# Four stages of a four-layer decoder kernel changed: the end by token, the HGRN2 ends with the first MLP product, the pool layer, and layer 3's weight splits

**Trace summary.** The page is one execution under the profiler, slowest core; times in us unless marked ns, Lnnn a source line. Parts: engine busy times, 40 slices in busy tenths (PEclk is TensorE's granted clock), DMA queues, the critical chain, the costliest instruction groups (busy, mean ns, idle before and its releaser), DMA issues.

```text
span 1243.4 us, 17205 instructions
## 1 busy us (share of the span) xinstructions
PE 1189.7 (96%) x6867; PEld 1040.1 (84%) x6867; DVE 798.5 (64%) x808; ACT 672.9 (54%) x787; POOL 47.8 (4%) x40
## 2 busy tenths in 40 slices
PE   6999899999999999999997999999989989999997
PEld 5999898888888989888886788888779988788885
DVE  6687756655656555755556776556777766755653
ACT  5955556545454444554445555545785575545451
POOL 4000000000001001000001100000100001000000
PEclk8999999999999999999998999999989999999999
DMA  9443235654455435545545456456433324564620
GB/s 344 152 136 102 82 122 169 204 201 172 166 206 203 137 105 191 182 166 202 202 132 191 172 187 224 160 202 203 134 104 111 120 76 136 190 216 166 220 87 34
DMA packets 84584, 202.38 MB, mean 163 GB/s; under 512 B 3253, under 2 KB 5383, under 8 KB 84272
## 3 DMA queue, kind: packets, MB, share of 16 engines
q1 hardware_dynamic: 84496, 201.58, 47.4%
q0 software_dynamic: 32, 0.02, 0.0%
HBM read 200.52 MB, written 1.06 MB: 162 GB/s over the span
## 4 chain that ended last, share of the span: by engine, by line
PE 77%; DVE 10%; ACT 7%; issue 4%; DMA 2%; POOL 0%; SPq 0%; DVEq 0%; ACTq 0%; POOLq 0%
PE misc L576 8%; PE acc L608 8%; PE hb L576 8%; PE acc L610 8%; PE acc L609 8%; PE misc L577 4%; PE hb L577 4%; DVE wlo L1318 4%; PE hb L517 3%; PE hb L519 3%; PE hb L520 3%; ACT whi L974 2%; PE acc L706 2%; PE hb L533 2%; PE hb L534 2%
## 5 line engine op out<-in xcount | busy, mean ns | idle before, releaser
L1318 DVE TENSOR_TENSOR wlo<-raw,whi 128x2048 fp32r<-128x2048 f32 x186 | 426.8, 2325 | 175.7 <-ACT whi L974 175.7
L974 ACT ACTIVATE whi<-raw 128x2048 fp32r<-128x2048 f32 x186 | 347.6, 1905 | 107.8 <-PE acc L610 91.6
L608 PE MATMUL acc<-whi,arena_r 128*128 128x512 f32 x512 | 200.5, 392 | 0.0
L610 PE MATMUL acc<-whi,arena_r 128*128 128x512 f32 x512 | 199.7, 390 | 0.0
L609 PE MATMUL acc<-wlo,arena_r 128*128 128x512 f32 x512 | 199.4, 390 | 0.0
L576 PE MATMUL hb<-xhl,whi 128*128 128x512 f32 x512 | 184.7, 402 | 5.2 <-DVE arena L1732 2.9
L576 PE MATMUL misc<-xhl,whi 128*128 128x512 f32 x512 | 182.7, 399 | 3.8 <-DVE xT L1716 3.6
L577 PE MATMUL hb<-xhl,wlo 128*128 128x256 f32 x512 | 144.1, 281 | 0.0
L577 PE MATMUL misc<-xhl,wlo 128*128 128x256 f32 x512 | 143.7, 281 | 0.0
L576 PEld LDWEIGHTS hb<-xhl,whi 128*128 128x128 f32 x512 | 96.9, 189 | 31.5 <-DVE arena L1732 4.0
L576 PEld LDWEIGHTS misc<-xhl,whi 128*128 128x128 f32 x512 | 96.2, 188 | 28.6 <-DVE xT L1716 4.2
(11 more groups left out here) (242 smaller groups left out, 1847.8 us busy)
## 6 DMA issues: line engine op xcount, KB each, us to landing
raw<-in_mlp_w_dram SPq DMA_DIRECT2D x128, 1024.0 KB, 5.4
raw<-in_a_w_in_dram SPq DMA_DIRECT2D x32, 1024.0 KB, 5.4
raw<-in_b_w_qkv_dram SPq DMA_DIRECT2D x12, 1024.0 KB, 7.2
raw<-in_a_w_out_dram SPq DMA_DIRECT2D x8, 1024.0 KB, 5.1
raw<-in_b_w_out_dram SPq DMA_DIRECT2D x4, 1024.0 KB, 5.1
arena<-in_x_dram SPq DMA_DIRECT2D x1, 1024.0 KB, 5.2
arena<-in_decay_dram SPq DMA_DIRECT2D x1, 1024.0 KB, 10.9
arena<-bias_rows SPq DMA_DIRECT2D x1, 1024.0 KB, 5.7
```

The costliest lines, as they stand in the source:

```text
L608: pe.matmul(o, ys, h, start=first and kt == 0, stop=False, skip_group_check=True)
L610: mm = pe.matmul(o, yl, h, start=False, stop=last and kt == 3, skip_group_check=True)
L974: act.activation(whi[:, g % 2, u, 0:n], raw[:, g % 2, u, 0:n], ACT.Copy).then_inc(hi_done, 1)
L1318: dve.tensor_tensor(wlo[:, g % 2, u, 0:n], raw[:, g % 2, u, 0:n], whi[:, g % 2, u, 0:n].bitcast(F32), ALU.subtract).then_inc(lo_done, 1)
```

**Starting point.**

- time of the profiled execution: 1245.68 us
- its span in the trace: 1243.4 us
- TensorE busy: 1189.7 us (96%)
- VectorE busy: 798.5 us (64%)
- ScalarE busy: 672.9 us (54%)
- GpSimd busy: 47.8 us (4%)
- granted TensorE clock, mean: 0.988
- granted clock in 140 to 160, 660 to 680, 680 to 700, 920 to 940 us: 0.91, 0.92, 0.91, 0.83
- last layer's back transposes, in two groups of 8: 1.04 and 1.09 us

**Reference program.**

```python
def pool_mixer(h, w_group, scale):
    ...
    for g, w in enumerate(C_WINDOWS):          # 2, 4, 8, 16
        cg = cs[:, :, g]
        shifted = jnp.pad(cg, ((0, 0), (w, 0), (0, 0)))[:, :s]
        count = jnp.minimum(pos1, float(w))[None, :, None]
        pooled.append((cg - shifted) / count)
    pooled = jnp.stack(pooled, axis=2)
    mixed = jnp.einsum('bsgc,gcd->bsgd', pooled - hg, w_group.astype(jnp.float32))
    return (mixed.reshape(bsz, s, D_MODEL) * scale.astype(jnp.float32)).astype(h.dtype)

def reference(...):
    ...
    for i in range(DEPTH):
        h = rmsnorm(x, norm_mix[i])
        y = ...                                # hgrn2 (0, 3), attention (1), pool (2)
        x = x + y.astype(x.dtype)
        x = x + sqrelu_mlp(rmsnorm(x, norm_mlp[i]), mlp_w1[i], mlp_w2[i]).astype(x.dtype)
    return rmsnorm(x, norm_final)
```

**Change tried.**

- End: `x_plain` (the last layer's x, tokens in order) is put into the four accumulators by products with the identity before the down products, which add to it; the norm is then taken per token from squares summed along the free dimension, and the four output quarters are written separately. Back transposes, sums over partitions and last transposes are gone.
- HGRN2 ends: third and fourth parts of the head norm come earlier, the output product's first half starts in the other two banks, and the splits move. The MLP's first group does its high-weight products before its low-weight ones.
- Pool layer: the squares are summed straight into token columns by TensorE (weights: squares, moving: one column of ones); the counts are in the band, which now has a low part also, so a third product is added.
- Layer 3: one ScalarE and two VectorE splits stand earlier.

```diff
-        m = ((s <= t) & (s > t - w)) - np.minimum(t + 1, w) * (s == t)
+        m = ((s <= t) & (s > t - w)) / np.minimum(t + 1, w) - (s == t)
...
-        out_banks = [hb[0], hb[1], misc[0], misc[1]]
...
-        up_pairs = [hb_pair, misc_pair]
+        out_banks = [misc[0], misc[1], hb[0], hb[1]]
+        pool_banks = [out_banks[0], out_banks[1], acc[0], acc[1]]
+
+        def x_of(n):
+
+            return x_plain if n == 2 * DEPTH - 1 else xT
+
+        up_pairs = [misc_pair, hb_pair]
...
+                if layer == DEPTH - 1:
+                    sp.wait_ge(x_ready, 4 * (2 * layer + 2))
+                    sp.dma_start(final_gain, norm_final.rearrange("(a d) -> a d", a=1).to_broadcast([P, D]))\
+                        .then_inc(final_gain_in, 16)
...
+            def square_columns(n, c):
+
+                pe.wait_ge(sq_ready, 2 * n + c + 1)
+                for t in range(TT):
+                    for f in range(4 * c, 4 * c + 4):
+                        mm = pe.matmul(out_banks[0][:, t:t + 1], hn[:, f, t * P:(t + 1) * P], ones[:, 0:1],
+                                       start=c == 0 and t == 0 and f == 0, stop=c == 1 and t == 1 and f == KT - 1,
+                                       skip_group_check=True)
+                if c:
+                    mm.then_inc(ms_mm, 1)
...
+                def wide(f, kt):
+
+                    need_x(2 * layer + 1, kt)
+                    return pe.matmul(out_banks[f][:, :], w_k(whi, g, kt, f * P, (f + 1) * P), xhl[:, kt, :, :],
+                                     start=kt == 0, stop=False, skip_group_check=True)
+
+                def narrow(f, kt):
+
+                    return pe.matmul(out_banks[f][:, 0:SEQ], w_k(wlo, g, kt, f * P, (f + 1) * P), xh[:, kt, :],
+                                     start=False, stop=kt == KT - 1, skip_group_check=True)
...
                 if r_at is None:
                     for half in range(2):
+                        kts = range(4 * half, 4 * half + 4)
+                        pe.wait_ge(hi_done, lo_at + half + 1)
                         for f in range(4):
-                            if half == 0:
+                            if half == 0 and (f < 2 or layer != 2):
                                 pe.wait_ge(x_ready, 4 * (2 * layer + 1) + 1 + f)
-                            mm = tile(f, 4 * half, 4 * half + 4)
+                            for kt in kts:
+                                wide(f, kt)
+                        pe.wait_ge(lo_done, lo_at + half + 1)
+                        for f in range(4):
+                            for kt in kts:
+                                mm = narrow(f, kt)
                             if half and f % 2:
                                 mm.then_inc(bank_ready, 1)
...
+            def x_by_token(c, t):
+
+                for f in range(4):
+                    pe.matmul(acc[2 * c + t][:, f * P:(f + 1) * P], x_plain[:, 4 * c + f, t * P:(t + 1) * P], ident[:, :],
+                              start=f == 0, stop=False, skip_group_check=True)
...
                     also = {1: lambda: diagonal_products(0), 9: lambda: quad_outputs(0), 10: lambda: diagonal_products(1),
-                            12: lambda: (oms_step(0), oms_step(1)), 13: lambda: quad_outputs(1)}
+                            12: lambda: (quad_outputs(1), oms_step(0), oms_step(1)),
+                            14: lambda: (oms_step(2), oms_step(3))}
...
+                    out_half(0, 0)
+                    out_half(1, 0)
                     pe.wait_ge(bank_free, free_count(layer) + 12)
-                    out_half(0, 0)
-                    oms_step(2)
-                    oms_step(3)
-                    out_half(1, 0)
                     out_half(2, 0)
                     out_half(3, 0)
...
-                    ones_mm(n)
-                    token_column(n)
+                        square_columns(n, c)
                     for k in range(4):
                         pe.wait_ge(yl_done, 2 * (k // 2) + 2)
                         for i in range(2):
                             f = 2 * k + i
-                            o = out_banks[k][:, i * SEQ:(i + 1) * SEQ]
+                            o = pool_banks[k][:, i * SEQ:(i + 1) * SEQ]
                             for t in range(TT):
-                                for y in (yh, yl):
-                                    at = 1024 + k % 2 * 512 + t * SEQ
-                                    mm = pe.matmul(o, y[:, t, f * P:(f + 1) * P],
-                                                   whi[:, g0 % 2, k // 2, at:at + SEQ],
-                                                   start=t == 0 and y is yh, stop=t == 1 and y is yl)
+                                at = 1024 + k % 2 * 512 + t * SEQ
+                                bands = [w[:, g0 % 2, k // 2, at:at + SEQ] for w in (whi, wlo)]
+                                for y, band in ((yh, bands[0]), (yh, bands[1]), (yl, bands[0])):
+                                    mm = pe.matmul(o, y[:, t, f * P:(f + 1) * P], band,
+                                                   start=t == 0 and y is yh and band is bands[0],
+                                                   stop=t == 1 and y is yl)
                         mm.then_inc(pool_mm, 1)
...
                 mlp_up(layer, g, 2 * g)
                 ones_mm(n + 1)
+                if layer == DEPTH - 1:
+                    for c, t in ((0, 0), (0, 1), (1, 0)):
+                        x_by_token(c, t)
                 mlp_up(layer, g + 1, 2 * (g + 1), hl0 + 2)
-                mlp_down(layer, g + 2, 0, 2 * (g + 2), hl0, first=True)
+                if layer == DEPTH - 1:
+                    pe.wait_ge(rstd_ready, n + 2)
+                    x_by_token(1, 1)
+                mlp_down(layer, g + 2, 0, 2 * (g + 2), hl0, first=layer < DEPTH - 1)
...
-            n = 2 * DEPTH
-            for f in range(KT):
-                pe.wait_ge(sq_ready, 2 * n + f // 4 + 1)
-                if f == 0:
-                    pe.wait_ge(rstd_ready, n)
-                mm = pe.matmul(hb[0][:, 0:SEQ], ones[:, :], hn[:, f, :], start=f == 0, stop=f == KT - 1)
-            mm.then_inc(ms_mm, 1)
-
-
-            for t in range(TT):
-                for c in range(2):
-                    for f in range(4 * c, 4 * c + 4):
-                        pe.wait_ge(hn_done, 2 * t + c + 1)
-                        mm = pe.transpose(acc[2 * t + c][:, f % 4 * P:(f % 4 + 1) * P],
-                                          hn[:, f, t * P:(t + 1) * P], ident[:, :])
-                    mm.then_inc(out_mm, 1)
...
+                        elif layer == 3:
+                            split_unit(g0 + 4, 0)
...
                             o_rstd(1)
                         if quarter == 13:
+                            o_squares(2)
+                            o_squares(3)
                             o_hi(0)
                             o_hi(1)
+                        if quarter == 14:
+                            o_rstd(2)
+                            o_rstd(3)
+                    o_hi(2)
+                    split_unit(out0 + 1, 0)
                     gate_silu_a(3)
-                    o_squares(2)
-                    o_squares(3)
                     gate_silu_b()
-                    split_unit(out0 + 1, 0)
-                    o_rstd(2)
-                    o_rstd(3)
+                    o_hi(3)
                     split_unit(out0 + 1, 1)
-                    o_hi(2)
-                    o_hi(3)
                 elif layer % 3 == 1:
                     def softmax(h):
...
-                    act.wait_ge(col_ready, n // 2 + 1)
+                    act.wait_ge(ms_mm, n + 1)
+                    ch.did(act.activation(rcol[:, :], out_banks[0][:, 0:TT], ACT.Ln, scale=1.0 / D, bias=eps_col[:, :]))
+                    ch.settle()
+                    act.activation(rcol[:, :], rcol[:, :], ACT.Exp, scale=-0.5).then_inc(rstd_ready, 1)
+                    act.wait_ge(rstd_ready, n + 1)
                     for c in range(2):
                         for t in range(TT):
                             act.wait_ge(bank_ready, b0 + 2 * c + t + 1)
                             act.activation(yh[:, t, c * CH:(c + 1) * CH], acc[2 * c + t][:, :], ACT.Copy,
                                            scale=rcol[:, t:t + 1]).then_inc(yh_done, 1)
+                    split(g0 + 1)
                 g = first_group[f"mlp{layer}"]
-                take_x(n + 1, {} if layer % 3 == 2 else {1: lambda: split_unit(g, 0), 5: lambda: split_unit(g, 1)})
+                take_x(n + 1, {} if layer % 3 == 2 else {1: lambda: split_unit(g, 0), 3: lambda: split_unit(g, 1)})
...
+            def final_squares(i):
+                act.wait_ge(acc_ready, 4 * (DEPTH - 1) + i + 1)
+                act.activation(final_sq[:, i % 2, :], acc[i][:, :], ACT.Square, accum_out=final_sums[:, i:i + 1])\
+                    .then_inc(sums_done, 1)
+
+            def final_norm(t):
+                own = slice(t, t + 1)
```

(143 more changed lines are left out.)

70 lines of the change are left out of this document (24 added, 46 removed).

**Effect.** About level: a run takes 0.26% less time than it did.

The changed kernel takes 1243.15 us, the median of 10 runs (1242.48 to 1244.41), against 1246.56 us (10 runs, 1244.47 to 1247.59) before: a ratio of 0.9974, 95% interval 0.9965 to 0.9982. It is faster by 3.4 us; 20 us were predicted, and the time lies outside the range of 1219 to 1236 us.

What follows compares the result with a forecast made beforehand. TensorE, busy 96% of the span, was taken as the limit. Gains of 7.5 (end), 8 (HGRN2 ends), 3 (pool), 2 (layer 3) and 1 us (clock) sum to 21.5, less some returning waits: 1226.5 us, range 1219 to 1236.

Steps and rivals of the forecast that it cites:

- That time is won only where TensorE idles, and the rest stays as it is: Whole kernel: TensorE, busy 96% of the span, gains only in idle places, the tail or where its clock is lowered.
- The end, 7.5 us net: Behind the last MLP product: tail 9 us shorter, 1.0 us of transposes gone, about 4 us of identity products added.
- The HGRN2 ends, 8 us: Two places: waits of 3.3 us (output bank) and 1.8 us (MLP's first group); 4 of 5 us won in each layer.
- the MLP's first group: MLP behind each HGRN2 end: TensorE's wait of 1.8 us at the group's last bank, behind a VectorE split, mostly goes.
- The pool layer, 3 us: Pool layer: wait before the band product, scale transpose and count multiplications shrink, a third band product is added; net 3 us.
- The third band product: Pool layer: the added product costs 16 records of 0.12 us, 2 us.
- the gain of some 5 us: Pool layer, before the third product's 2 us: the 2.5 us wait, scale transpose and four count multiplications shrink; net 3 us.
- Layer 3's splits, 2 us: Layer 3: TensorE waited 4.8 and 2.6 us with a split in the silu chain; moving it takes about 2 us.
- The clock, 1 us: Four stretches with TensorE's clock lowered to 0.83 to 0.92: shorter gaps spare part of it, 1 us.
- The strongest way to the other side: Earlier splits delay gate and score chains, late low-weight products starve the next group, identity products cost: 1251 us; slower 0.02.

Runs made afterwards that it cites:

- 82 columns: The changed kernel with its tile of gains widened from 74 back to 82 columns, 8 of them unused: 1235.19 us, ratio to before 0.9908.
- 98 columns: The changed kernel with its tile of gains widened from 74 to 98 columns, 24 of them unused: 1238.15 us, ratio to before 0.9927.

**Why the prediction was wrong.**

The forecast was 1226.5 us; the kernel took 1243.15 us, 3.4 us less than before. The main cause of the small gain is one that no step named: the change narrows a small tile by 8 columns, which moves the tiles behind it by 32 bytes, and with that the 32 groups of down products, which the diff does not touch, take 11.19 us instead of 10.95 us each. With 8 unused columns put back and nothing else changed, the kernel took 1235.19 us: 8.0 us. Why the place of a tile changes the pitch stays open. The rest of the miss lies in the HGRN2 ends, where one late split cost 7.1 us, and in the pool layer.

- **That time is won only where TensorE idles, and the rest stays as it is.** This is the step that failed first. The sum held TensorE's pitch outside the touched stages constant. It went from 228 to 233 ns a product there (10.95 and 11.19 us over 48), at a granted clock of 1.00 in both.
- **The end, 7.5 us net.** Right in its mechanism, and too cautious. The tail behind the last product fell from 15.7 to 5.2 us (10.5 us, 9 forecast). The 16 products with the identity took 2.84 + 1.05 = 3.9 us (4 forecast), 3.4 us from start to start, yet layer 3's first MLP stretch grew only by 1.2 us: as in layer 0, the new order of its first group won 2 us. Both stretches of the end together are 9.7 us shorter.
- **The HGRN2 ends, 8 us.** Wrong; two parts, judged apart. The step that failed is that a wait taken away at the first output bank is time won. The wait of 3.3 us for the gate bank went, but TensorE ran into the next limit: the split of the output weights' second group was ready at 163.7 us in layer 0; before it was ready at 162.6 us, and TensorE came for it only at 163.95 us. It waited 5.1 and 4.7 us there, and the granted clock of the next 20 us fell to 0.91 and 0.83 (in the kernel with the 8 columns put back). From the last scan level to the MLP the ends became 1.5 and 2.0 us longer there, instead of 3.3 us shorter. That the split's place was the cause was shown: moved ahead of the third head pair's rounding, it gave 7.1 us (1228.11 against 1235.19 us), with waits of 2.7 us and the clock at 1.00. The other part, the MLP's first group, came out in size, 2.0 us in layer 0 (27.2 to 25.2) for the 1.8 us counted, but by luck: the wait of 1.8 us at its last bank, which was to go, was still 1.3 us. What went is a wait of 1.5 us behind the group, for VectorE's reading of its banks. Layer 3 shows it before the change:

```profile
1059.96 0.50 PE L576 MATMUL hb<-xhl,whi 128*128 128x512 f32 x1 [1.54 <-DVE arena L1732]
```

- **The pool layer, 3 us.** Wrong. The layer took 71.4 us before and 71.5 us with the 8 columns put back. The third band product cost about the 2 us counted for it: with it left out the stretch from the first band product to the MLP was 6.5 us for 8.3 us, and the kernel took 1232.62 us against 1235.19 us. The step that failed is the gain of some 5 us that was set against it. The wait before the band product, 2.5 us, was to shrink and became 2.8 us. From the layer's first product to the first band product the layer won only 0.3 us (14.5 to 14.2). A product with ones and a transpose, 1.6 us, and the waits ahead of them, 0.9 and 1.0 us, went, but the 16 products for the column sums that came took 3.7 us of TensorE. The stretch behind that point was 7.25 us before, so without the third product it would have won 0.7 us. The column sums in the changed kernel:

```profile
672.44 1.84 PE L488 MATMUL misc<-ones,hn 128*128 128x1 f32 x16
...
677.10 1.84 PE L488 MATMUL misc<-ones,hn 128*128 128x1 f32 x16
```

- **Layer 3's splits, 2 us.** Right ahead of the scans: their first level stood 66.2 us behind layer 2's last product before and 64.3 us after; with the three splits put back it was 66.2 us again. In the changed kernel 1.5 us of it was lost in the scans, where the clock fell to 0.71 in one stretch of 5 us; in two of five traces with the moved splits it did not fall.
- **The clock, 1 us.** Wrong in sign: the mean of the profiled executions went from 0.988 to 0.985; the two longer waits in the HGRN2 ends have a part in it, since with the split moved ahead it was 0.993 (0.989 to 0.993 over four runs).
- **The strongest way to the other side**, 1251 us, named splits that delay the gate chain and a next group starved of its low parts. A late split was the mechanism of one loss, in another place, and it did not outweigh the end.

**What to carry to other kernels.**

When a tile that is allocated ahead of others changes its size, keep the old size with unused columns and measure with and without it: an edit of a few bytes can take back most of what the work on the schedule wins (here 8.0 of 11.4 us), and it shows in the trace as the same products at another pitch in a loop that nobody touched. When a wait is taken away, read on in the rows of before for the operand that comes next, and at what time it is ready: here the next one had only 1.35 us to spare (ready at 162.60 us, needed at 163.95 us). Price a wait of several microseconds with the clock behind it.

**What the runs showed of the hardware.**

- The pitch of back-to-back products of 512 columns depends on where the tiles lie. The second arena at byte 211840: 10.95 us for the 48 down products, in all five kernels that have it there. At 211808, 211872 and 211904: 11.19 us. The 64 up products, none of whose operands moved, took 11.29 us at the first three places and 11.10 us at 211904. Products of 256 columns that take the same tile as their moving operand were not slower at the other places: 0.120 us from start to start before and with 82 columns, 0.118 us after and with 98 columns, 0.117 us at 211872. Why is not known.
- The Trainium skill ("SBUF — State Buffer", "Operand start alignment") asks only that an operand start at a multiple of its element size and says that this is about legality, not speed; all four addresses meet it.
- The Trainium skill ("TensorE: Matmul & The Clock Gate", "Wait — 56ns, not 53.3ns?") gives 215.7 ns from start to start for 512 columns at the full clock. The down products stood at 228 and 233 ns, so both places are above it.
- A sum of squares over 128 partitions into one column of 128 tokens, a float32 product of two records of one moving column each, costs TensorE about 0.23 us (3.7 us for 16), twice the 0.12 us of one high or low product of 256 columns.
